# Router logits from un-normalised turned rows, in a two-layer hybrid block with routed experts

### What is the reference?

```python
def rmsnorm(x, g):
    y = x32 * lax.rsqrt(jnp.mean(x32 * x32, axis=-1, keepdims=True) + EPS)
    return (y * g.astype(jnp.float32)).astype(x.dtype)

def hierarchical_moe(y, w_group, b_group, w_router, b_router, w1, w3, w2):
    g_prob = softmax(einsum('nd,dg->ng', xt, w_group) + b_group)      # 4 groups
    e_logits_all = einsum('nd,gde->nge', xt, w_router) + b_router     # 8 experts in each
    ...  # the best group, its two best experts, each expert: silu(x w1) * (x w3) w2

for layer in range(DEPTH):
    y = rmsnorm(h, norm_mix[layer])
    y = mixer(y)                       # ends in merged @ w_out
    h = h + y
    h = h + hierarchical_moe(rmsnorm(h, norm_ffn[layer]), ...)
```

### What was edited?

The turned tile is now made from `h` itself, as soon as its two additions are done. The router's weights are multiplied once in each layer by the norm's gain, loaded as a column for each chunk. The logits are multiplied by the inverse root in the routing, ahead of the bias. The scaled rows are still made, for the experts. In the first output stage the last tile's scaling moves behind the last copy. In the second output stage the turn comes ahead of the logits of the tile before, and both copies follow one step behind the product instead of two. Semaphores of the convolution stage are given back and cleared after it.

```diff
+        def turn_residual(pe, done, t, bank):
+            r = rows_of(t)
+            pe.wait_ge(*done)
+            hc = h[0:r, t, :].rearrange("p (q c) -> p c q", c=KC)
+            for half in range(2):
+                for c in range(4):
+                    last = pe.transpose(ps[:, bank + half, c * P:c * P + r], hc[:, 4 * half + c, :], ident[0:r, 0:r])
+                last.then_inc(s_turned, 1)
+
+        def load_column_gain(sp, gain):
+            sp.dma_start(gcol[:, :], gain[0:1, :].rearrange("o (q c) -> (o q) c", c=KC)).then_inc(s_router, 16)
+
+        def scale_router(dve, L, wr):
+            dve.wait_ge(s_router, 16 * (len(router_loads) + 2 * (L + 1)))
+            dve.tensor_tensor(wr[:, :, :], wr[:, :, :], gcol[:, :].unsqueeze(2).to_broadcast([P, KC, NL]), ALU.mult).then_inc(s_scaled, 1)
...
# first output stage
                     for dst, src, done in loads:
                         sp.dma_start(dst, src).then_inc(done, 16)
+                    load_column_gain(sp, A["norm_ffn0"])
                     prefetch(sp)
...
-                                turn_rows(pe, i - 1, ORDER[i - 1], xn, bank_of(i - 1))
+                                turn_residual(pe, (s_add, 2 * i), ORDER[i - 1], bank_of(i - 1))
                             elif i:
                                 if i == 1:
-                                    pe.wait_ge(s_wr, loaded)
+                                    pe.wait_ge(s_scaled, 1)
...
                 def _(dve):
                     own_places(dve)
+                    scale_router(dve, 0, wr)
...
-                        if i < NT:
+                        if i < NT - 1:
                             scale_rows(dve, i, ORDER[i], gbc, xn)
+                    scale_rows(dve, NT - 1, ORDER[NT - 1], gbc, xn)
...
# routing
-                    dve.tensor_tensor(Lg[0:META, NT - 1, :], logits[0:META, NT - 1, :], br[0:META, :], ALU.add).then_inc(dve_chain.sem, 1)
+                    dve.scalar_tensor_tensor(out=Lg[0:META, NT - 1, :], in0=logits[0:META, NT - 1, :], scalar=inv_root[0:META, NT - 1:NT],
+                                             in1=br[0:META, :], op0=ALU.mult, op1=ALU.add).then_inc(dve_chain.sem, 1)
                     dve_chain.n += 1
                 do(dve.tensor_tensor(Lg[:, 0:NT - 1, :], logits[:, 0:NT - 1, :],
+                                     inv_root[:, 0:NT - 1].unsqueeze(2).to_broadcast([P, NT - 1, NL]), ALU.mult))
+                do(dve.tensor_tensor(Lg[:, 0:NT - 1, :], Lg[:, 0:NT - 1, :],
                                      br.unsqueeze(1).to_broadcast([P, NT - 1, NL]), ALU.add))
...
# second layer: in the stage ahead of the second output stage
+                        load_column_gain(sp, A["norm_ffn1"])
...
                         for j in range(2, JOBS):
                             add_conformer(dve, j)
+                        scale_router(dve, 1, router_w)
                         multiply_spectra(dve, 0)
...
# second output stage, TensorE
-                        pe.wait_ge(s_router, 16 * (len(router_loads) + 2))
...
+                            if 1 <= t < NT:
+                                turn_residual(pe, (s_add, 2 * t), t - 1, 2 * (t - 1))
+                            if t == 2:
+                                pe.wait_ge(s_scaled, 2)
                             if t >= 2:
                                 last = logits_of(pe, t - 2, t - 2, hy, yh, router_w, 0)
-                            if 1 <= t < NT:
-                                turn_rows(pe, t - 1, t - 1, xn, 2 * (t - 1))
...
# second output stage, VectorE and ScalarE
                             if 1 <= t < NT:
+                                copy_high(dve, t - 1, t - 1, yh, 2 * (t - 1))
                                 scale_rows(dve, t - 1, t - 1, gbc, xn)
-                            if t >= 2:
-                                copy_high(dve, t - 2, t - 2, yh, 2 * (t - 2))
...
-                        for t in range(NT + 1):
+                        for t in range(NT):
                             if t < NT - 1:
                                 act.wait_ge(s_add, 2 * t + 2)
                                 square_and_root(act, t, t, xn)
-                            if t >= 2:
-                                copy_low(act, t - 2, t - 2, hy, 2 * (t - 2))
+                            if t >= 1:
+                                copy_low(act, t - 1, t - 1, hy, 2 * (t - 1))
```

More of the change, by code:

```diff
@@ L163, in build @@
         posx, idx = sb("posx", [P, 2, NT], I32), sb("x_rows", [P, PAIRS], I32)
-        s_xt = sem("rows_stored")
+        s_xt, s_scaled = sem("rows_stored"), sem("router_scaled")
+        gcol = sb("gain_columns", [P, KC])
         def on_right(scope, name, shape):
@@ L286, in load_out_weights, with out_phase @@
                 sp.dma_start(wo[:, k, :], w[k * P:(k + 1) * P, :]).then_inc(s_wo, 16)
-        def out_phase(x, cols, wo, s_wo, loads, prefetch, gbc, xn, wr, s_wr, loaded, s_lg):
+        def out_phase(x, cols, wo, s_wo, loads, prefetch, gbc, xn, wr, s_lg):
             s_job, s_add = sem_again("out_product"), sem_again("out_added")
@@ L534, in route_vector @@
                 do(dve.memset(Lg[:, NT - 1, :], 0.0))
-                dve.wait_ge(s_router, 16 * (len(router_loads) + L + 1))
+                dve.wait_ge(s_router, 16 * (len(router_loads) + 2 * (L + 1)))
                 dve.wait_ge(s_lg, 1)
@@ L1651, in build @@
           out_phase(mT, time_cols, wo, s_wo, [(gbc[:, :], A["norm_ffn0"], s_gain), (wr[:, :, :], A["router_w0"], s_router)],
-                    lambda sp: ring.fill(sp, range(EARLY)), gbc, xn, wr, s_router, 16 * (len(router_loads) + 1), s_lg)
+                    lambda sp: ring.fill(sp, range(EARLY)), gbc, xn, wr, s_lg)
         with held:
@@ L1706, in build @@
                 cb = al("cf_b", [P, HYC])
-                s_dw = sem("c1_depthwise")
+                s_dw = scope.enter_context(nc.semaphore("c1_depthwise"))
                 feat = al("feat", [HY_EMB, 2 * FL])
@@ L1728, in fold @@
                     dve.tensor_copy(zf[:, c, :, 0:1], hy[:, c, 0:1].unsqueeze(1).to_broadcast([P, 2, 1])).then_inc(s_zf, 1)
-                s_taps, s_pad, s_job, s_ea, s_ed, s_cv = (sem(f"c1_{n}") for n in (
+                s_taps, s_pad, s_job, s_ea, s_ed, s_cv = (scope.enter_context(nc.semaphore(f"c1_{n}")) for n in (
                     "taps_loaded", "pads_set", "product", "act_copied", "gated", "short_done"))
@@ L1879, in _ @@
                         dve.wait_ge(s_dw, CFK * HYC)
+                clear(s_dw, s_taps, s_pad, s_job, s_ea, s_ed, s_cv)
             s_wz, s_wc, s_lng = sem("c5_z_w_loaded"), sem("c5_conformer_w_loaded"), sem("c4_gains_loaded")
```

### Where does the old version spend its time?

How to read it: one execution, slowest core, us unless ns; L and a number is a source line. 1 busy time by engine, 2 the same in 40 slices (tenths; PEclk the granted TensorE clock), 3 DMA queues, 4 the chain that set the end, 5 groups by cost and what they waited for, 6 DMA issues and landing times. The chain is left out here.

```text
span 1465.1 us, 16237 instructions
## 1 busy us (share of the span) xinstructions
PE 1200.9 (82%) x6394; PEld 770.9 (53%) x6394; DVE 559.6 (38%) x1058; ACT 270.8 (18%) x510; POOL 214.5 (15%) x264
## 2 busy tenths in 40 slices
PE   6999898889679987872999969978888689977770
PEld 5784565545445554442788844334355545644440
DVE  2401476542412221116299983174432312211114
ACT  3000555421111110102121240211101101111001
POOL 1110121100042222112000011021200222211102
PEclk9999899899779999995899999989997599999996
DMA  8200039444359999966322210000145589999965
GB/s 270 97 15 0 13 105 321 168 199 194 156 217 378 417 419 418 418 251 223 92 72 72 97 61 0 0 1 0 58 186 231 201 329 418 418 418 417 410 220 195
DMA packets 73304, 299.47 MB, mean 204 GB/s; under 512 B 29725, under 2 KB 30237, under 8 KB 46920
## 3 DMA queue, kind: packets, MB, share of 16 engines
q1 hardware_dynamic: 58440, 272.35, 48.1%
q0 software_dynamic: 14464, 25.49, 4.8%
q10 hardware_dynamic: 320, 0.52, 0.2%
HBM read 291.26 MB, written 48.96 MB: 232 GB/s over the span
## 5 line engine op out<-in xcount | busy, mean ns | idle before, releaser
L699 PE MATMUL ps<-m_w,m_xgT 128*64 128x256 f32 x1056 | 247.9, 389 | 49.3 <-DMA m_w<-in_moe_w 45.0
L700 PE MATMUL ps<-m_w,m_xgT 128*64 128x256 f32 x1056 | 248.7, 390 | 0.0
L699 PEld LDWEIGHTS ps<-m_w,m_xgT 128*64 128x64 f32 x1056 | 145.8, 141 | 145.4 <-issue 89.5
L1779 PE MATMUL ps<-yT_c,c_w 128*128 128x264 f32 x640 | 147.8, 395 | 0.6 <-PEq L932 0.6
L700 PEld LDWEIGHTS ps<-m_w,m_xgT 128*64 128x64 f32 x1056 | 145.8, 141 | 0.0
L717 PE MATMUL ps<-m_w,m_hT 128*64 128x512 f32 x264 | 129.0, 612 | 16.9 <-issue 15.5
L1779 PEld LDWEIGHTS ps<-yT_c,c_w 128*128 128x128 f32 x640 | 124.6, 195 | 23.8 <-issue 1.8
L718 PE MATMUL ps<-m_w,m_hT 128*64 128x512 f32 x264 | 130.1, 616 | 0.0
L775 POOL DMA_INDIRECT ys_rows<-rows,m_y_rows x64 | 63.6, 994 | 368.7 <-DVE rows L747 368.1
L743 DVE COPY m_hT<-ps 128x128 f32<-128x128 f32 x66 | 19.2, 291 | 248.9 <-PE ps L709 248.9
L747 DVE COPY rows<-ps 128x512 f32<-128x512 f32 x66 | 45.6, 692 | 147.5 <-PE ps L718 147.5
(11 more groups left out here) (339 smaller groups left out, 1683.0 us busy)
## 6 DMA issues: line engine op xcount, KB each, us to landing
m_w<-in_moe_w SPq DMA_DIRECT2D x198, 1024.0 KB, 24.7
ys_rows<-in_zeros SPq DMA_DIRECT2D x24, 512.0 KB, 24.1
c_w<-in_wc SPq DMA_DIRECT2D x20, 512.0 KB, 3.5
a_w<-in_wa SPq DMA_DIRECT2D x13, 512.0 KB, 5.3
xs_rows<-in_zeros SPq DMA_DIRECT2D x8, 512.0 KB, 8.2
qkT<-in_a_w_out SPq DMA_DIRECT2D x8, 512.0 KB, 25.4
xt_rows<-rows SPq DMA_DIRECT2D x8, 512.0 KB, 2.6
h<-in_x SPq DMA_DIRECT2D x4, 512.0 KB, 7.4
```

Source lines behind the costliest of these rows:

```text
L699: pe.matmul(ps[C, bank, 0:HID], x[:, c, :], w1[r][:, c, :], start=c == 0, stop=c == KC - 1)
L700: last = pe.matmul(ps[UP, bank, 0:HID], x[:, c, :], w3[r][:, c, :], start=c == 0, stop=c == KC - 1)
L1779: last = pe.matmul(ps[:, 2 * s + n, 0:HT], wr[:, j % R, c, :], yT[:, c, n * HT:(n + 1) * HT], start=c == 0, stop=c == KC - 1)
```

### How long did it take before?

| | before |
|---|---|
| median of three runs | 1471.21 us |
| the profiled execution | 1467.36 us, span 1465.1 us |
| mean granted clock of TensorE | 0.917 |
| PE busy | 1200.9 us (82%) |
| DVE busy | 559.6 us (38%) |
| ACT busy | 270.8 us (18%) |
| first output stage: load of the router's weights issued | 311.21 us |
| first output stage: first addition on VectorE | 313.39 us |
| first output stage: first operation of the routing behind it | 390.44 us |
| second output stage: first operation of the routing behind it | 1141.93 us |
| median time from issue to landing of a 512 KB load of `c_w` | 3.5 us |

### Faster or slower?

Change in run time: -1.5%.

| | before | after |
|---|---|---|
| median, first comparison | 1469.31 us (4 executions, 1467.12 to 1471.81) | 1443.99 us (4 executions, 1441.16 to 1447.65) |
| the profiled execution | 1467.36 us, span 1465.1 us | 1447.65 us, span 1445.5 us |
| mean granted clock of TensorE | 0.917 | 0.923 |
| PE busy | 1200.9 us | 1190.9 us |
| first output stage, first instruction to first routing operation | 79.56 us (310.88 to 390.44) | 78.17 us (310.24 to 388.41) |

The change made the kernel faster by 25.3 us by the medians: the ratio is 0.985, with a 95% interval of 0.9803 to 0.9897. The two traced executions are 19.6 us of span apart, and 20.0 us of that lie in the second output stage. The traced execution of after is the longest of its four and the one of before is near the bottom of its four, so this pair tells less than the medians do.

A forecast was written before the change was run, and what follows sets the result against it. The prediction took the second output stage as bound by TensorE waiting on a long hand-off, then running at half pace. Terms -17 - 3.5 + 2 + 1 = -17.5 us gave 1453.5 us, range 1448 to 1461.

The forecast's parts named there:

- root and scaling leave the path: Second output stage: residual rows are turned as soon as added, so the turn no longer waits for root and scaling.
- the reordering covers the copies: Second output stage: a product or another tile's logits stands between a turn and its logits.
- all later work moves forward: After the second output stage: routing and experts follow the logits, and expert weights are fetched as buffers come free.
- The rival: Experts bound by weight loads swallow the gains, scaling costs remain: about 1473 us; within 0.3% had 0.05, slower 0.02.
- the second stage's gain: Second output stage, tail and earlier gaps together: 14 to 19 us saved, likeliest 17.
- two idle times and about 3 us of slow work: Second output stage before the last product: idle times of 2.2 and 2.9 us and half-pace work behind them go.
- the tail: Second output stage, last product's end to last logits: 18.2 us falls to 7.7, or about 12; saves 6 to 10.
- The first output stage: Last turn loses 2.2 us idle and some slow pace, 3 to 4 us; start loses about 2 us waiting for loads.
- The small costs: Extra routing operation in each layer and scaling in the filter stage: about 1 us together.

### Why was the prediction right in its mechanism and missed the time?

**The main cause.** The second output stage fell from 60.4 to 40.4 us, and the whole kernel's span by 19.6 us. In that stage TensorE no longer idles (10.15 us before, 0.4 us after), and the same 160 matmul entries take 40.0 instead of 50.35 us, because the clock no longer falls behind each gap. With the second stage's change alone, the kernel took 1446.4 us, beside 1447.2 us with the whole change and 1468.2 us before. Both parts are needed. With only the order changed, each turn still waited 2.17 us for the scaled rows and the stage took 58.9 us. With only the rows changed, the logits still waited 2.87 us for a copy and the stage took 55.6 us. Either kind of gap alone brought the clock down: the last logits ran at half pace in both.

**The direction and the place: right.** The prediction said that root and scaling leave the path, that the reordering covers the copies, and that all later work moves forward. The first expert output of the second layer came 20.6 us earlier (1181.25 to 1160.61), and the last 21.2 us earlier. The rival, in which the weight loads swallow the gain, did not occur.

**The steps that missed.** The prediction took the second stage's gain as 14 to 19 us, likeliest 17; it measured 20.0 us in the first pair of traces. It is 21.7 us with three later traces (two of the changed kernel, one with weight loads held back besides), where the stage's opening product ran wholly at full pace. Its two terms were these:

- Before the last product it expected two idle times and about 3 us of slow work, 8.1 us. Measured: 8.8 us (from the stage's start to the end of the last product, 41.8 us before and 33.0 us after).
- In the tail it expected 6 to 10 us, leaving room for the clock to drop midway; the likeliest sum of 17 leaves about 9. Measured: 11.2 us (18.2 to 7.0 us). This was the mis-sized term. The clock did not drop: the prediction's own figure at full pace, 7.7 us, was slightly more than what was measured. Taken from 18.2 us it gives 10.5 us, which the stated 6 to 10 us left out.

The Trainium skill, "TensorE: Matmul & The Clock Gate", section "What's actually happening", says that the throttled clock is the default and that activity releases it. The traces agree in part. With the whole change, the eight groups of small matmuls behind the last product follow without a gap and stayed at 0.98 to 1.13 us each, at a granted clock of 1.00. With only the order changed, the same eight groups stood behind one gap of 2.17 us and took 1.76 to 1.95 us each. They ran without a further gap, yet the granted clock stayed at 0.50 for their last 11.6 us: this activity did not release it there.

**The first output stage: net right.** It was forecast as 3.5 us gained at the end and 2 us lost at the start. Measured at the end: 4.8 us (8.6 us from the last logits but one to the end of the stage's logits before, 3.8 us after). Measured at the start: 2.05 us of later start, and 1.44 us more for the first full product, which ran partly at the lower clock behind the longer gap. That pace loss was not in the forecast. The stage gained 1.4 us, against 1.5 us forecast, so here two errors cancelled by luck: more was gained at the end and more was lost at the start.

**The small costs: right.** About 1 us was forecast. Measured: 0.41 and 0.35 us in the two routings (first operation to the first reduction), and 0.27 us from the convolution's start to the second output stage, where the scaling of the weights stands.

**The time itself.** Forecast was 1453.5 us with a range of 1448 to 1461 us; measured 1444.0 us. Of the 9.5 us, 1.9 us are the starting value (1471.2 us in three executions, 1469.3 us with a fourth), and about 3 us are the second stage. Later medians of the kernel before were lower still, 1468.2 and 1465.5 us, and its distance to the changed kernel was 21.0 and 20.6 us, 3.5 and 3.1 us more than the 17.5 us forecast. What is left in the first comparison, about 5 us, no trace explains, and it is no more than single executions differ by: the same changed kernel took 1436.7 to 1452.6 us in twelve executions, with medians of 1444.0, 1447.2 and 1444.9 us. The range took three executions that agreed within 4.4 us for the level. The kernel before took 1453.4 to 1473.5 us in 19 others.

**What stays open.** Executions of one kernel differ by up to 20 us. Two places were seen. In the second layer's experts a scatter and the weight loads meet, and TensorE then waits 6.3 us or not at all. And ahead of the first output stage, which no edit touches, the eight traces are already up to 5.1 us apart (that stage starts at 309.6 to 314.8 us). Holding the loads back took the scatter's wait in the first layer from 5.1 to 2.0 us, but the kernel took 1443.9 us beside 1444.9 us. So it is not shown that the collision makes the spread, nor where the rest comes from.

### What carries over to other kernels?

When an engine waits in several places of one loop, count the gaps that are left after each part of a change: here two halves worth 1.5 and 4.8 us alone gave 20.0 us together, because each 2.2 or 2.9 us gap that stayed also brought the slow clock back. Price the slow clock from the trace, by the same instruction behind a gap and without one, and put the full-pace figure inside the range if no gap will be left. Factors that act per row (the inverse root) or per input channel (the gain) can leave the path ahead of a product: one goes to its result and the other to its weights, where the work is small (0.31 and 0.46 us here). The load of the gain can still cost more than the multiplication: VectorE waited 1.72 us for it in the first output stage.

### What the hardware did that was not expected

- The clock fell within 2.5 us behind every gap of 2.17 to 2.87 us in the second output stage. With the order alone changed, three such gaps went with a product at half pace (3.76 us for four entries) and a tail at half pace.
- Shorter gaps did not decide it alone. At the end of the first output stage 0.88 us of idle time was followed by sixteen logits matmuls in 1.95 us in four traces and in 3.55 us in one, with the loads held back in a later stage. At its start 1.77 us of idle time left a product at full pace (7.13 us) and 3.83 us did not (8.57 us).
- The clock held through 7 us of small matmuls with 36 columns and transposes, in all traces of the changed kernel. Where it was already down, it stayed down through 11.6 us of the same work without a gap.
- The landing of eight indirect stores took 1.95 us or 7.64 us as GpSimd's wait shows it, by whether the 1 MB weight loads were issued 1.0 us behind or 0.4 us ahead of the last store. With loads 0.7 and 0.4 us behind it was 4.29 and 5.42 us. The Trainium skill, "DMA: Bandwidth & Descriptors", section "Queues, rings and completion order", says that a semaphore's increment lands only after every earlier write of that DMA engine, across its queues. The waits fit that, and so does the first layer's wait, 1.97 us with the loads held back and 5.10 us without; they would also fit plain sharing of the engines, and no run here tells the two apart.
